# Conditioning products of the input projection stage as plain float32 in four 32-column strips

**Trace summary.** The page is one execution under the profiler, slowest core; times in us unless marked ns, Lnnn a source line. Parts: engine busy times, 40 slices in busy tenths (PEclk is TensorE's granted clock), DMA queues, the critical chain, the costliest instruction groups (busy, mean ns, idle before and its releaser), DMA issues. The chain is left out here.

```text
span 1832.0 us, 28742 instructions
## 1 busy us (share of the span) xinstructions
PE 1687.3 (92%) x11500; PEld 1559.9 (85%) x11500; DVE 1113.9 (61%) x1843; ACT 689.5 (38%) x1298; POOL 539.9 (29%) x326
## 2 busy tenths in 40 slices
PE   6899997899999999998999887999999899999986
PEld 2699995688878887776999887999999799999985
DVE  2412114635667887763435477777777888888755
ACT  3312213234455565652324343333333333343322
POOL 1554541100000000000234445322221666666621
PEclk9899997689999999998999897999999999999998
DMA  9244434411111010012640232254455654333331
GB/s 300 75 122 104 111 109 111 126 46 47 47 32 43 28 39 28 24 50 86 204 141 35 69 114 73 77 162 139 128 155 163 215 189 142 128 128 128 116 116 70
DMA packets 211818, 193.24 MB, mean 105 GB/s; under 512 B 47014, under 2 KB 179218, under 8 KB 211650
## 3 DMA queue, kind: packets, MB, share of 16 engines
q1 hardware_dynamic: 203971, 181.18, 32.5%
q10 hardware_dynamic: 7718, 10.29, 1.7%
HBM read 143.83 MB, written 49.92 MB: 106 GB/s over the span
## 5 line engine op out<-in xcount | busy, mean ns | idle before, releaser
L1257 PE MATMUL gate_ps<-h_hi,gate_w_cut 128*128 128x344 f32 x768 | 228.7, 346 | 7.3 <-ACT gate_sum L1380 5.1
L2397 POOL TENSOR_TENSOR s_w_lo<-s_w_raw,s_w_hi 128x512 fp32r<-128x512 f32 x84 | 122.6, 1466 | 310.6 <-DVE s_w_raw L2882 254.3
L2141 ACT ACTIVATE s_w_hi<-s_w_raw 128x512 fp32r<-128x512 f32 x196 | 115.0, 624 | 180.2 <-DVE s_w_raw L2882 108.1
L2671 PE MATMUL ff_acc<-fq_hi,s_w_hi 128*128 128x258 f32 x784 | 160.1, 286 | 13.9 <-DVE yq L3023 7.2
L2671 PE MATMUL ff_acc<-fq_hi,s_w_lo 128*128 128x258 f32 x784 | 159.0, 284 | 0.0
L2671 PE MATMUL ff_acc<-fq_lo,s_w_hi 128*128 128x258 f32 x784 | 158.8, 284 | 0.0
L1257 PEld LDWEIGHTS gate_ps<-h_hi,gate_w_cut 128*128 128x128 f32 x768 | 142.7, 195 | 14.4 <-ACT gate_sum L1380 7.7
L3023 DVE TENSOR_TENSOR yq<-yq,ff_acc 128x516 f32<-128x516 f32 x180 | 122.3, 685 | 40.3 <-PE ff_acc L2671 37.9
L1448 DVE TENSOR_TENSOR p_lo<-pT,p_hi 128x512 fp32r<-128x512 f32 (+1 forms) x148 | 101.4, 686 | 69.6 <-ACT p_hi L1364 69.1
L1353 ACT ACTIVATE prob<-scores,bias 128x640 f32<-128x640 f32 (+7 forms) x192 | 106.0, 558 | 99.3 <-DVE bias L1421 50.1
L1559 POOL MEMSET qz<- 128x576 f32 x1 | 0.6, 584 | 467.5 <-POOLq L130 467.5
(11 more groups left out here) (405 smaller groups left out, 4454.7 us busy)
## 6 DMA issues: line engine op xcount, KB each, us to landing
s_w_raw<-in_w_ff_dram SPq DMA_DIRECT2D x120, 256.0 KB, 5.0
fq_raw<-f_pairs SPq DMA_DIRECT2D x49, 516.0 KB, 7.1
wa_rest<-in_w_ada_dram SPq DMA_DIRECT2D x16, 1024.0 KB, 5.4
f_pairs<-f_stage SPq DMA_DIRECT2D x14, 1032.0 KB, 4.6
f_pairs<-f_stage SPq DMA_DIRECT2D x14, 774.0 KB, 7.5
gate_spill<-gate_sum SPq DMA_DIRECT2D x48, 172.0 KB, 1.9
gates<-gate_spill SPq DMA_DIRECT2D x16, 516.0 KB, 4.9
wa<-in_w_ada_dram SPq DMA_DIRECT2D x8, 1024.0 KB, 9.7
```

The source lines that it names most:

```text
L1257: last = pe.matmul(gps[:, 0:CH], gw_cut[:, 1 - u % 2, a, k], h[:, k, c * CH:(c + 1) * CH], start=(k == 0 and n == 0), stop=(k == KD - 1 an ...
L2141: act.activation(w_hi[s][:], w_raw[s][:], ACT.Copy).then_inc(ws_hi, 1)
L2397: pool.tensor_tensor(w_lo[s][:], w_raw[s][:], w_hi[s][:].bitcast(F32), ALU.subtract).then_inc(ws_lo_pool, 1)
L2671: last = pe.matmul(to[:, c], a, x[:, c * HQ:(c + 1) * HQ], start=(first and k == 0 and n == 0), stop=(k == len(xs) - 1 and n == 2), skip_g ...
```

**Timings so far.**

| what | value |
| --- | --- |
| time, median of 3 runs | 1827.87 us (1827.17 to 1829.53) |
| span of the profiled execution | 1832.0 us |
| TensorE busy over the span | 92% |
| ScalarE, GpSimd busy over the span | 38%, 29% |
| the stage's products (line 202) | 1080, 231.8 us busy (overlapping) |
| conditioning products (lines 551 and 552) | 256, 64.2 us busy (overlapping) |
| GpSimd splits of conditioning weights (line 575) | 16, 73.5 us busy |
| records of line 415 in the first stage | 128, for 64 products in the code |
| from 160 to 200 us: PE, ACT, POOL busy; clock | 40.0, 8.1, 20.3 us; 1.00 |
| from 280 to 300 us: PE busy; clock | 10.8 us; 0.73 |

**Reference program.**

```python
def adaln(c, w_ada, b_ada):
    m = jnp.einsum('nd,de->ne', jax.nn.silu(c), w_ada) + b_ada
    return tuple(jnp.split(m[:, None, :], 6, axis=-1))
...
h = rms_norm(x, g_pre_mix) * (1.0 + scale1) + shift1
q, kv_c, kv_s, kv_w, g_nsa, u, g_merge = project_in(h, w_in)
...
x = x + gate1 * rms_norm(m, g_post_mix)
h = rms_norm(x, g_pre_mlp) * (1.0 + scale2) + shift2
...
x = x + gate2 * rms_norm(f, g_post_mlp)
```

**Change tried.** The weights are no longer split: TensorE multiplies the raw float32 weights with c in plain float32. The stationary operand is c padded with zeros to 32 columns, and the eight products of a chunk go round four groups of 32 output rows (32 columns of the array each), two products to each. The turn sums the four groups through a larger `fold`. The loads keep their waits; the products now wait for the load alone.

```diff
-            c_st = at("c_st", [P, KD, NC2], F32R)
-            fold = at("fold", [NC2, 1 + NS])
+            STRIP = 32
+            STRIPS = P // STRIP
+            c_st = at("c_st", [P, KD, STRIP])
+            fold = at("fold", [P, 1 + NS])
...
-            arow = buf.small("arow_rest", [NC2, 2, AC])
+            arow = buf.small("arow_rest", [P, 2, AC])
...
-            adaP = psum(st, "ada_rest", [NC2, AC])
+            adaP = psum(st, "ada_rest", [P, AC])
...
             def condition(pe, c):
 
-                pe.wait_ge(walo_ready, c + 1)
+                pe.wait_ge(wa_loaded[c % 2], 16 * (c // 2 + 1))
                 if c:
                     pe.wait_ge(arow_ready, c)
                 else:
                     pe.wait_ge(cst_ready, 1)
                 for k in range(KD):
-                    pe.matmul(adaP[:], c_st[:, k], wa_hi[:, k], start=(k == 0), stop=False, skip_group_check=True)
-                    last = pe.matmul(adaP[0:1 + NS], c_st[:, k, 0:1 + NS], wa_lo[:, c % 2, k], start=False, stop=(k == KD - 1),
-                                     skip_group_check=True)
+                    z = k % STRIPS * STRIP
+                    last = pe.matmul(adaP[z:z + STRIP], c_st[:, k], wa[:, c % 2, k], start=(k < STRIPS),
+                                     stop=(k >= KD - STRIPS), skip_group_check=True)
                 last.then_inc(ada_done, 1)
...
-            def cut_ada_hi(act, c):
-
-                act.wait_ge(wa_loaded[c % 2], 16 * (c // 2 + 1))
-                if c:
-                    act.wait_ge(ada_done, c)
-                act.activation(wa_hi[:], wa[:, c % 2], ACT.Copy).then_inc(wahi_ready, 1)
-
-            def cut_ada_lo(pool, c):
-
-                pool.wait_ge(wahi_ready, c + 1)
-                pool.tensor_tensor(wa_lo[:, c % 2], wa[:, c % 2], wa_hi[:].bitcast(F32), ALU.subtract).then_inc(walo_ready, 1)
...
-                    dve.wait_ge(chi_ready, 1)
-                    dve.tensor_tensor(c_st[:, :, 1 + NS:NC2], cT[:], c_st[:, :, 0:1 + NS].bitcast(F32), ALU.subtract)
-                    dve.tensor_tensor(fold[:], ident[0:NC2, 0:1 + NS], ident[0:NC2, 1 + NS:NC2], ALU.add).then_inc(cst_ready, 1)
+                    dve.memset(c_st[:, :, 1 + NS:STRIP], 0.0)
+                    dve.tensor_copy(c_st[:, :, 0:1 + NS], cT[:])
+                    dve.tensor_reduce(fold[:], ident[:].rearrange("p (g c) -> p c g", g=STRIPS)[:, 0:1 + NS], AX.X, ALU.add)\
+                       .then_inc(cst_ready, 1)
```

More of the change, by code:

```diff
@@ L527, in hybrid_step @@
             wa = at("wa_rest", [P, 2, KD, AC])
-            NC2 = 2 * (1 + NS)
-            c_st = at("c_st", [P, KD, NC2], F32R)
-            fold = at("fold", [NC2, 1 + NS])
+            STRIP = 32
+            STRIPS = P // STRIP
+            c_st = at("c_st", [P, KD, STRIP])
+            fold = at("fold", [P, 1 + NS])
             assert at.at[0] <= buf.CONSTS + 5 * buf.SLAB
-            wa_lo = buf.slabs(2, wa_at)("wa_rest_lo", [P, 2, KD, AC], F32R)
-            wa_hi = buf.slabs(5, 3 * 8192)("wa_rest_hi", [P, KD, AC], F32R)
             behind_arow = buf.tail
-            arow = buf.small("arow_rest", [NC2, 2, AC])
+            arow = buf.small("arow_rest", [P, 2, AC])
             buf.tail = behind_arow
-            adaP = psum(st, "ada_rest", [NC2, AC])
+            adaP = psum(st, "ada_rest", [P, AC])
             adaT = psum(st, "ada_turned", [P, AC // P, 1 + NS])
@@ L540, in hybrid_step @@
             ada_done, arow_ready, adaT_done, ada_taken = (sem(n) for n in ("ada_rest_done", "arow_rest_ready", "ada_rest_turned", "ada_rest_taken"))
-            wahi_ready, walo_ready, chi_ready, cst_ready = (sem(n) for n in ("wa_rest_hi_ready", "wa_rest_lo_ready", "c_hi_ready", "c_st_ready"))
+            cst_ready = sem("c_st_ready")
             def condition(pe, c):
-                pe.wait_ge(walo_ready, c + 1)
+                pe.wait_ge(wa_loaded[c % 2], 16 * (c // 2 + 1))
                 if c:
@@ L605, in _ @@
                 def _(act):
[L606 to L611, removed]
+                    for u in range(NU - 2):
+                        g.cut_hi(act, u // 2 + 1, u % 2)
                 @block.gpsimd
                 def _(pool):
[L615 to L619, removed]
+                    for u in range(NU - 2):
+                        g.cut_lo(pool, u // 2 + 1, u % 2)
                 @block.tensor
```

**Estimate beforehand.** TensorE was taken to set the stage's pace; -6.5 us at the last chunk plus 2 to 4 us given back in fifteen chunks, with some weight on better overlap, made about -5 us: 1823 us, between 1808 and 1840.

**After the run.** Run time went down by 1.1%.

The changed kernel takes 1806.91 us (median of four runs, 1805.32 to 1810.34) against 1827.52 us for the kernel before (four runs, 1825.8 to 1829.53). The ratio is 0.9889, interval 0.9873 to 0.9904: 20.6 us, 1.1%, faster.

What follows compares the result with a forecast made beforehand.

Steps and rivals of the forecast that it cites:

- What bounds the stage: Conditioning stage: TensorE sets the pace without a gap; splits removed from ScalarE and GpSimd are worth nothing between units.
- The last chunk: Stage end: raw weights let the last products start near 283.1 us; next stage begins 6 to 7 us earlier.
- Plain float32 alone: Chunk products: a plain float32 product leaves two records of 0.22 us; eight in a row cost 3.5 us.
- How strips overlap: Fifteen chunks: each costs 0.1 to 0.3 us more than 1.88 us, giving back 2 to 4 us.
- the full overlap: Chunk products: four strips fully at once cost 0.9 us; fifteen times 0.9 us come off, about 1808 us.
- The low end of the range: Whole kernel: 1808 us, the forecast's figure if the strips overlap fully in the fifteen chunks.

**Why the prediction was wrong.**

The forecast was 1823 us, between 1808 and 1840, and the kernel took 1806.91 us: the direction was right and the gain was four times as large, just outside the range. In what follows a unit is 72 products of the projection, a chunk is the eight products (with split weights: sixteen) of 256 conditioning columns behind a unit, its turn the small products that turn its sums into columns, a strip a group of 32 columns of the array with 32 output rows of its own, and a record one entry of the trace.

The main cause of the measured outcome: four column strips of the array work fully at once, so that the eight plain float32 products of a chunk take 1.00 us where the sixteen split products took 1.88 us. With all products in one strip, and all else of the change kept, a chunk took 3.57 us and the kernel 1851.53 us, slower than before the change. Strips save 2.57 us a chunk, 38.6 us over fifteen chunks; plain float32 in one strip costs 3.57 - 1.88 = 1.69 us a chunk, 25.4 us; the difference is 13.2 us of the gain. Another 6.7 us come at the sixteenth and last chunk, mostly because it no longer waits for its split, and about 1 us around the chunks, where a turn became cheaper by 0.18 us and the step from the strips back to the unit dearer by 0.10 us.

**What bounds the stage.** Said: TensorE, busy without a gap, and the freed ScalarE and GpSimd are worth nothing between units. Right: GpSimd's busy time fell from 20.25 to 7.20 us in a stretch of 40 us, and the 72 products of a unit took 10.90 us before and 11.00 us after. That both engines idled most of the stage was misread for GpSimd, which was busy for half of it; nothing hung on that.

**The last chunk.** Said: its split runs in series after the chunk before; without it its products take about 2 us, and the next stage begins 6 to 7 us earlier. The wait was read rightly: with that split alone put back TensorE waited 5.55 us, the stage grew by 5.6 us and the kernel took 1811.63 us. The size came out, 11.91 us down to 5.19 us from the turn of the last chunk but one to the next stage's first product, 6.72 us less, but in part by luck, as two misses cancelled. The turn of the last chunk was expected some 3.5 us after the one before it and came after 270.61 - 268.45 = 2.16 us, because the products overlapped fully. And the next stage, which had begun 0.30 us after VectorE's last operation, now begins 1.64 us after it, behind SyncE's issue of the loads of the cached pages (done at 273.19 us, VectorE at 272.00 us): 1.34 us lost that were not foreseen.

**Plain float32 alone.** Said: two records a product, 0.22 us each, 3.5 us for eight products in a row. Right: with one strip a chunk took 3.57 us.

**How strips overlap: the step that failed.** Said: a chunk gets dearer by 0.1 to 0.3 us, and the fifteen chunks give back 2 to 4 us of the 6.5 us gained at the last chunk. No run shows this term: it was the author's assumption of a partial overlap, about 2.0 us a chunk, and no row of the trace before stood under it, since nothing there used more than one strip in the conditioning products. What the runs showed in its place: the sixteen records ran four at a time, in four steps of about 0.21 us, 1.00 us in all: -0.88 us a chunk, about -13 us in fifteen chunks. A reordered version shows that records do not start in the order that the kernel writes: with the two products of a strip next to each other, where that order would make thirteen steps and 2.8 us (the estimate above), the chunk still took 1.02 us. Whether the compiler or TensorE brings them forward stays open. The forecast did price the full overlap, and then gave it too little weight. It also added it up wrongly: at 0.9 us a chunk against 1.88 us, 1.0 us comes off and not 0.9, which makes 1827.87 - 6.5 - 15 = 1806.4 us in place of 1808 us. The low end of the range stood on that very case, with no room below it and 1.6 us too high; the measured time is half a microsecond above the right sum.

At 256 columns of float32 a chunk is faster than with one strip by 3.57 / 1.85 = 1.9 with two strips in use, and by 3.57 / 1.00 = 3.6 with four.

**Around the strips.** The forecast has no number of its own for what the new shapes change before and behind a chunk's products. It has two sides. Behind the strips there is a gap of 0.41 us in the weight loads, and the next unit's first three products take 87.72 - 87.14 = 0.58 us instead of 0.48. The turn, though, became cheaper now that its stationary operand has 128 rows in place of 18: it starts 98.61 - 98.14 = 0.47 us after the unit's last three products began, against 99.14 - 98.58 = 0.56 us, and lasts 0.44 us until the chunk's first product, against 0.53 us. That is 0.18 us gained and 0.10 us lost in each unit, 1 us over the stage that the forecast did not have.

**The sum.** Fifteen chunks at 0.88 us are 13.2 us; fourteen units at 0.08 us are 1.1 us; the end of the stage with the last chunk 6.7 us: 21.0 us, where the traces have 21.3 us for the stage and the medians 20.6 us for the kernel.

**What to carry to other kernels.**

Where few columns are stationary (here nine, padded to 32) and the sum over rows has several steps (here eight), put the steps into four 32-row groups of one accumulator and add the groups in a product that is there anyway: here that divided the time by 3.6 (3.57 to 1.00 us a chunk), made plain float32 cheaper than the float32r splits (1.88 us), and freed two engines of the splitting. With two groups a chunk only broke even (1.85 us against 1.88 us). So compare times and not numbers of records: here both forms have sixteen records a chunk, but the plain ones follow each other by 0.22 us, divided by the strips, and the split ones by 0.12 us. When a parameter rests on an overlap that no row shows, keep the cases of the forecast apart, and let the range reach past the extreme one.

**What was not expected of the hardware.**

- The order in which the products of the strips stand in the kernel made next to no difference: round the strips a chunk took 1.00 us, strip by strip 1.02 us, both with four records running from the start.
- The turn's small products, between products of 128 rows, took longer with a stationary operand of 18, 32 or 64 rows than with one of 128: 0.53 us, 0.54 us and 0.54 us against 0.44 us until the chunk's first product. With 18 rows the kernel before shows it in the timeline of weight loads:

```profile
98.43 0.50 PEld L202 LDWEIGHTS in_acc<-h_hi,w_lo 128*128 128x128 f32 x3
99.13 0.52 PEld L562 LDWEIGHTS ada_turned<-fold,arow_rest 18*128 18x128 f32 x4 [0.21 <-issue]
99.67 0.10 PEld L551 LDWEIGHTS ada_rest<-wa_rest_hi,c_st 128*18 128x18 f32 x1
```

  There is a gap of 0.21 us ahead of the turn, for which the profile shows no wait. With 128 rows the loads of the turn begin at 98.45 us, before those of the unit are through (97.99 + 0.50 us), and there is no gap. The kernels with one strip and with two, whose turns have 32 and 64 rows, take 0.54 us for the turn, within 0.01 us of that with 18. Behind the strips there is one of 0.41 us, and what makes either is not shown. That of 0.41 us is there with all products in one strip too, while the kernel before, whose products have 18 stationary columns and split (float32r) operands, goes back to the unit without one; no run changes the number of columns and the type apart.

```profile
101.32 0.09 PEld L552 LDWEIGHTS ada_rest<-wa_rest_lo,c_st 128*9 128x9 f32 x1
101.44 0.47 PEld L202 LDWEIGHTS in_acc<-h_hi,w_hi 128*128 128x128 f32 x3
```
